# Attention weights out of PSUM by two engines: ScalarE one bank, VectorE the other, in a hybrid decoder step

## Chip, cores and metric

The kernel runs on one core of a Trainium2 chip. The metric is the device time of one execution in microseconds (us), as the median of several runs. A clock of 1.00 in the profile is the higher of TensorE's two levels, 2.4 GHz.

## What is computed

One layer over a prompt of 2048 + 16 positions and 8 sample rows. The input projection feeds a convolution branch and a sparse attention branch. For each query the 256 best keys are chosen by an indexer; the kernel keeps this choice as a mask and then computes attention densely under it. The part that the change touches is this:

```python
logits = jnp.einsum('btngd,btknd->btngk', qg, k_sel).astype(jnp.float32) * (HEAD_DIM ** -0.5)
logits = logits + bias.astype(jnp.float32)
logits = jnp.where(valid[:, :, None, None, :], logits, -jnp.inf)
p = jax.nn.softmax(logits, axis=-1)
o = jnp.einsum('btngk,btknd->btngd', p.astype(v_sel.dtype), v_sel)
...
mix = jnp.concatenate([conv_y * jax.nn.silu(gc), attn_o * jax.nn.silu(ga)], axis=-1)
return mix @ w_out
```

There are 8 heads of 64 in 2 key groups, so head j of the first group and head j + 4 are worked on together: these are the two "sides" of a step.

## The kernel before

The program runs in stages: norm and keys, projection and choice of keys (to about 830 us), attention with the convolution woven in (`attend_and_convolve`, about 830 to 1407 us), and the output projection (`mix_out`, 1412 us to the end). Only the third stage is touched.

In it the queries are cut into 17 tiles of 128, taken from the last (16) down to 0. A tile has four steps p, one for each pair of heads; the last tile, with 16 rows, has one. Tile i sees i + 1 blocks of 128 keys. Each engine has its own program, written out by hand, with semaphores between them. A step goes through these:

- **Logits** (TensorE, lines 1761 and 1762): q times the keys into one of two PSUM banks `psU`, in pieces of up to 512 columns; first the pieces of side 0, then of side 1. `take_u` waits until VectorE has emptied the bank two pieces back.
- **Sums** (VectorE, line 1660): logits plus mask or band (`bm`, made by GpSimd) into `L`, with the maximum of the piece. After a side's pieces line 1665 makes its negated maximum `nm`. A piece that crosses the start of the band is two operations.
- **Exponential** (ScalarE, `exps`, line 1514): one for each side, in place in `L`, with the row sum.
- **Transposes** (TensorE, line 1772): the weights turned, in groups of up to 4 blocks for both sides (8 transposes), into one of two PSUM buffers `psT` of 1024 columns, two banks each.
- **Copy** (ScalarE, `evac`, line 1487): the whole group from `psT` to `pts`, up to 1024 columns in one instruction. `take_pt` and the products wait for it.
- **Products** (TensorE, line 1788): the values times `pts`, summed over the blocks in `psO`. In the profile each matrix product of 32-bit floats counts as two instructions, so a full group is 16 rows.

The number of groups by tile is 4 for tiles 15 to 12, 3 for 11 to 8, 2 for 7 to 4 and 1 for 3 to 0, and they hold 4, 3, 2 or 1 blocks. TensorE runs one step ahead with the logits; its order in step p is:

```python
if more:
    logits(p + 1, 0, 2)
transposes(p, *gs[0])
if more > 2:
    logits(p + 1, 2, 4)
if len(gs) > 1:
    transposes(p, *gs[1])
...
for e, g in enumerate(gs):
    products(p, *g)
    if e == 0 and more > 6:
        logits(p + 1, 6, more)
    if e + 2 < len(gs):
        transposes(p, *gs[e + 2])
```

So what VectorE does in its round p + 1 (the sums of step p + 1) runs beside TensorE's step p. After the sums a round of VectorE may hold: `invert` after a tile's last step (reciprocal and copy, lines 1637 and 1639; TensorE transposes them, line 1868), `finish` of a tile one round later (two multiplications of 512 columns), the additions of the convolution (20 jobs in rounds 3 to 17), and the norm of the convolution: `sums`, `subtract_mean`, `square_sums` and `normalise`, each 1024 columns, in rounds 18 to 47, of which two rounds of each three hold two. The first sum of a tile waits for GpSimd's band.

Of the kernel before, what the change touches and what calls it, by code (L numbers as in the profile page):

```python
# [19 lines left out]
P = 128  # L20
# [1117 lines left out]
def attend_and_convolve(nc, t, mem):  # L1138
# [45 lines left out]
    with ExitStack() as ctx:  # L1184
# [70 lines left out]
        pe_u, dve_u = sem("pe_u"), sem("dve_u")  # L1255
        pe_pt, act_pt, pe_pv = sem("pe_pt"), sem("act_pt"), sem("pe_pv")
        nm_ready, exp_done, ri_ready, bm_ready, tile_done = sem("nm_ready"), sem("exp_done"), sem("ri_ready"), sem("bm_ready"), sem("tile_done")
# [9 lines left out]
        last_conv = lambda q: pt_no["C", (q + 1) * PER_Q - 1] + 1  # L1267

        act_copies = lambda job: 1 + sum(1 for j in ptjobs[:pt_no[job]] if j[0] != "C")

# [211 lines left out]
        def _(act):  # L1482
# [34 lines left out]
            for p, (i, j) in enumerate(pairs):  # L1517
                for e, (b, k) in enumerate(groups(p)):
                    job = ("T", p, b, k)
                    n = t_no[job]  # L1520
                    act.wait_ge(pe_pv, NS + 1 + max(0, n - 1))
                    m = sides(p) * k * P
                    evac(job, pts[:, n % 2, 0:m], PT[:, pt_no[job] % 2, 0:m])
                    if e == 0 and len(groups(p)) > 2 and p + 1 < NP_:
                        exps(p + 1, 0)
# [33 lines left out]
        def _(dve):  # L1559
# [16 lines left out]
            def sample_out():  # L1576
                dve.wait_ge(pe_pv, NS + 1)
                for side in range(2):
                    rows = slice(64 * side, 64 * side + 64)
                    V.tensor_copy(som[rows, :, :], OT[rows, 0, 0:NS * NH].rearrange("p (b g h) -> p g h b", b=NS, g=2)[:, side])  # L1580
                dr().then_inc(som_done, 1)

            def convolved(e, q, a, k):
# [57 lines left out]
            for p, (i, j) in enumerate(pairs):  # L1641
# [4 lines left out]
                if p >= 2:  # L1646
                    dve.wait_ge(pe_pv, pv_after(p - 2))
                for side in range(sides(p)):
                    head, b = (j + 4 * side if p else 0), (2 * p + side) % 4
                    m = 0  # L1650
                    for a, k in bank_pieces(i):
# [6 lines left out]
                        for x0, x1, far in spans:  # L1658
# [3 lines left out]
                            m += 1  # L1662
                        last.then_inc(dve_u, 1)
                    dr()
                    V.tensor_reduce(nm[:, b:b + 1], mx[:, b, 0:m], AX.X, ALU.max, negate=True).then_inc(nm_ready, 1)  # L1665
                if p == 0:
                    sample_out()
# [18 lines left out]
                if p == 0:  # L1686
                    dve.wait_ge(exp_done, 1)
                    V.reciprocal(ri[:, 0, 0:1], es[:, 0, GRP - 1:GRP])
                    dr()
                    V.tensor_scalar(L0[:, 0:LP], L0[:, 0:LP], ri[:, 0, 0:1], None, ALU.mult).then_inc(ri_ready, 1)  # L1690
            dve.wait_ge(exp_done, sides_before(NP_))
            invert(NT - 1)
# [3 lines left out]
        def _(pe):  # L1696
# [10 lines left out]
            def take_pt(job):  # L1707
                n = pt_no[job]
                if n >= 2:
# [3 lines left out]
                    else:  # L1713
                        pe.wait_ge(act_pt, act_copies(back))
                return PT[:, n % 2]
            pe.wait_ge(pg_in, 16 * 2 * hp)
# [47 lines left out]
            def transposes(p, b, k):  # L1764
                pt = take_pt(("T", p, b, k))
                for side in range(sides(p)):
# [4 lines left out]
                    for e in range(k):  # L1771
                        last = T.transpose(pt[:, (side * k + e) * P:(side * k + e + 1) * P],  # L1772
                                           Lrow((2 * p + side) % 4, (b + e) * P, (b + e + 1) * P), ident)
                last.then_inc(pe_pt, 1)

            def products(p, b, k):
                i, j = pairs[p]
                job = ("T", p, b, k)
                pe.wait_ge(act_pt, act_copies(job))
                for e in range(k):  # L1780
                    rows = min(P, width(i) - (b + e) * P)
                    for side in range(2):
                        if p == 0:
# [5 lines left out]
                                        vs[0:rows, b + e, 64 * side:64 * side + 64],  # L1789
                                        pts[0:rows, t_no[job] % 2, (side * k + e) * P:(side * k + e + 1) * P],  # L1790
                                        start=(b + e == 0), stop=(b + e == nblk(i) - 1))
# [508 lines left out]
```

## Time and profile before

| | |
|---|---|
| median of 3 runs | 1612.57 us (1610.35 to 1618.23) |
| profiled execution | 1615.44 us |
| its span | 1613.7 us |
| mean granted clock of TensorE | 0.964 |
| busy: TensorE matmul, weight load | 1455.1 us (90%), 1276.2 us (79%) |
| busy: VectorE, ScalarE, GpSimd | 1010.9 us (63%), 681.1 us (42%), 400.5 us (25%) |
| chain that ended last | from 1412 us on, nearly all TensorE in line 2171 (output projection) |

PE is TensorE's matmuls and PEld its weight loads, DVE is VectorE, ACT ScalarE, POOL GpSimd. A row of the timeline gives the start, the duration, the engine, the line, the tiles and in brackets how long the engine had been idle and what ended that. The chain of waits goes back only to 1412 us, since that stage starts from loads of what attention has written; how long attention takes is read from its own stretches and waits. "issue" in brackets is idle time that no wait in the profile explains.

### The profile page before, as it was taken

To read this page: it belongs to the slowest core of one execution; us is meant where nothing else is said; L and a number is where in the kernel's file an instruction comes from. 1 tells how busy PE (TensorE), PEld (TensorE's weight loads), DVE (VectorE), ACT (ScalarE), POOL (GpSimd) and SP (SyncE) were. 2 spreads that over 40 slices of the span, in tenths; PEclk is the share of its full clock that TensorE was granted. 3 is DMA by queue.
4 is the path that set the end of the run, shared out by engine and by line. 5 is a ranking of instruction groups with operands and counts; after the bars stand their busy time and mean duration, and the time that the engine had idled before them with its cause. 6 is when DMAs were issued, how large, how long until landed. Compare 5 with 4: busy or idle time off the path is not lost. (4 is left out here: it accounts for less than half of the span.)

```text
span 1613.7 us, 27718 instructions
## 1 busy us (share of the span) xinstructions
PE 1455.1 (90%) x10518; PEld 1276.2 (79%) x10518; DVE 1010.9 (63%) x2128; ACT 681.1 (42%) x1108; POOL 400.5 (25%) x264
## 2 busy tenths in 40 slices
PE   5798996997998978999979999999998888689998
PEld 5686896996998967999957888877777766468886
DVE  3342798888999888888843455455766665543322
ACT  4444522225221235223212655556566656563331
POOL 2112132450212750331222101111222342122220
PEclk9998998999999999999986999999999999899999
DMA  7742156130338450312457152351111215475542
GB/s 229 237 126 54 30 110 141 51 111 1 94 85 279 123 155 1 103 52 79 127 152 181 39 121 48 74 120 36 36 54 47 90 57 151 117 182 170 161 157 98
DMA packets 183097, 172.69 MB, mean 107 GB/s; under 512 B 58700, under 2 KB 155092, under 8 KB 182444
## 3 DMA queue, kind: packets, MB, share of 16 engines
q1 hardware_dynamic: 176956, 155.01, 35.1%
q10 hardware_dynamic: 5496, 14.85, 3.0%
q8 instruction: 84, 1.38, 0.4%
q0 software_dynamic: 512, 1.05, 0.2%
q14 instruction: 49, 0.40, 0.1%
HBM read 109.35 MB, written 58.19 MB: 104 GB/s over the span
## 5 line engine op out<-in xcount | busy, mean ns | idle before, releaser
L845 PE MATMUL psum<-xh,wh 128*128 128x384 f32 (+1 forms) x1040 | 344.0, 331 | 25.5 <-ACT hst L782 14.4
L845 PE MATMUL psum<-xh,wl 128*128 128x384 f32 (+1 forms) x1040 | 340.7, 328 | 0.0
L845 PE MATMUL psum<-xl,wh 128*128 128x384 f32 (+1 forms) x1040 | 340.7, 328 | 0.0
L1487 ACT ACTIVATE pts<-psT 128x768 f32<-128x768 f32 (+3 forms) x172 | 150.4, 875 | 218.3 <-PE psT L1772 193.4
L1660 DVE CUSTOM_DVE_ANT_0 L<-psU,mask 128x512 f32<-128x512 f32 (+3 forms) x260 | 148.1, 594 | 121.2 <-PE psU L1762 110.8
L845 PEld LDWEIGHTS psum<-xh,wh 128*128 128x128 f32 x1040 | 196.9, 189 | 28.2 <-ACT hst L782 17.0
L845 PEld LDWEIGHTS psum<-xl,wh 128*128 128x128 f32 x1040 | 197.0, 189 | 0.0
L845 PEld LDWEIGHTS psum<-xh,wl 128*128 128x128 f32 x1040 | 196.8, 189 | 0.0
L995 DVE TENSOR_SCALAR_CACHE_REDUCE hit<-big,T 128x1792 bf16<-128x1792 f32 (+8 forms) x120 | 184.6, 1538 | 11.7 <-issue 0.9
L693 POOL TENSOR_TENSOR wl<-uw,wh 128x1024 fp32r<-128x1024 f32 x44 | 121.5, 2762 | 276.0 <-ACT wh L730 276.0
L1788 PE MATMUL psO<-pts,vs 128*64 128x128 f32 x2176 | 154.3, 282 | 19.0 <-ACT pts L1487 17.9
L1514 ACT ACTIVATE L<-L,nm 128x1920 f32<-128x1920 f32 (+16 forms) x129 | 154.9, 1202 | 23.8 <-DVE nm L1665 23.6
L1788 PEld LDWEIGHTS psO<-pts,vs 128*64 128x64 f32 x2176 | 117.0, 137 | 52.7 <-ACT pts L1487 28.6
L1772 PE MATMUL psT<-cst,L 128*128 128x128 f32 x1105 | 152.9, 279 | 0.4 <-DVE L L1690 0.3
L1761 PE MATMUL psU<-keys,qt 128*128 128x512 f32 (+3 forms) x320 | 135.6, 425 | 15.8 <-DVE mx L1660 15.0
L1772 PEld LDWEIGHTS psT<-cst,L 128*128 128x128 f32 x1105 | 128.1, 143 | 17.9 <-issue 6.7
L1762 PE MATMUL psU<-iqs,qt 128*128 128x512 f32 (+3 forms) x320 | 116.1, 372 | 0.0
L2103 DVE TENSOR_TENSOR res<-psO,xr 128x1024 f32<-128x1024 f32 x17 | 20.8, 1225 | 129.4 <-PE psO L2171 129.4
L1761 PEld LDWEIGHTS psU<-keys,qt 128*128 128x128 f32 x320 | 61.4, 192 | 44.7 <-DVE mx L1660 29.4
L2171 PE MATMUL psO<-woh,fh 128*128 128x512 f32 x272 | 84.9, 394 | 11.4 <-DVE fl L2103 8.8
L855 PE MATMUL psum<-keys,iqs 128*128 128x512 f32 (+4 forms) x172 | 69.7, 407 | 27.2 <-ACT uw L791 20.9
L791 ACT ACTIVATE uw<-psum 128x1024 f32<-128x1024 f32 (+6 forms) x100 | 76.7, 807 | 40.9 <-DVE big L944 24.7
(274 smaller groups left out, 2409.9 us busy)
## 6 DMA issues: line engine op xcount, KB each, us to landing
uw<-in_w_in SPq DMA_DIRECT2D x28, 512.0 KB
uw<-in_w_in SPq DMA_DIRECT2D x32, 256.0 KB
qt<-d_q SPq DMA_DIRECT2D x16, 512.0 KB, 4.5
xst<-in_x_prompt SPq DMA_DIRECT2D x15, 512.0 KB, 3.9
xr<-in_x_prompt SPq DMA_DIRECT2D x15, 512.0 KB, 4.5
out_y_prompt<-fin SPq DMA_DIRECT2D x15, 512.0 KB, 3.0
gate<-d_ga SPq DMA_DIRECT2D x17, 256.0 KB, 4.6
d_mix<-mix SPq DMA_DIRECT2D x17, 256.0 KB, 2.2
```

What stands on the lines that cost most here:

```text
L693: nc.gpsimd.tensor_tensor(out=wl[:, n % 2], in0=wst[:, n % 2], in1=wh[:, n % 2].bitcast(f32), op=ALU.subtract).then_inc(w_lo, 1)
L791: nc.scalar.activation(r[:, m % 2, 0:job[4]], u[:, 0:job[4]], ACT.Relu).then_inc(act_job, 1)
L845: last = nc.tensor.matmul(u[:, 0:k * P], a[:, w % 2, cc, :], x[:, s0:s0 + k, cc, :], start=(cc == 0 and e == 0), stop=(cc == KC - 1 and e ...
L995: V.tensor_scalar(hit[:, 0:width(i)], sc[c], at[:, c:c + 1] if len(at.shape) == 2 else at[:, c], 0.0, ALU.is_ge, ALU.add, accum_out=into[: ...
L1487: A.activation(out, src, ACT.Copy).then_inc(act_pt, 1)
L1514: A.activation(Lrow(b, 0, width(i)), Lrow(b, 0, width(i)), ACT.Exp, bias=nm[:, b:b + 1], accum_out=es[:, n % 2, j % GRP + 4 * side:j % GRP ...
L1660: last = V.tensor_tensor_reduce(out=Lrow(b, x0, x1), in0=u[:, x0 - a:x1 - a], in1=in1, scale=1.0, scalar=3 * NEG, op0=ALU.add, op1=ALU.max ...
L1761: T.matmul(u[:, 0:k], q, kh[:, side, a:a + k], start=True, stop=False)
L1762: T.matmul(u[:, 0:k], q, kl[:, side, a:a + k], start=False, stop=True).then_inc(pe_u, 1)
L1772: last = T.transpose(pt[:, (side * k + e) * P:(side * k + e + 1) * P], Lrow((2 * p + side) % 4, (b + e) * P, (b + e + 1) * P), ident)
L1788: last = T.matmul(OT[64 * side:64 * side + 64, tile_no[i] % 2, j * P:(j + 1) * P], vs[0:rows, b + e, 64 * side:64 * side + 64], pts[0:rows ...
L2171: last = T.matmul(O[:, s, h * 512:(h + 1) * 512], a[:, n % FS, c, :], b[:, c, h * 512:(h + 1) * 512], start=(c == W_ORDER[0] and e == 0), ...
```

## The change

The turned weights are laid with side 1 always at column 512 of the buffer, so that side 0 lies in one bank and side 1 in the other. ScalarE's copy takes side 0 alone, in the place where it took both. A new function `second_side` of VectorE copies side 1, and a new semaphore `dve_pt` counts it; the products and the reuse of a `psT` buffer wait for both engines. In VectorE's round p the copies of step p - 1 are laid so: the first group's after the second piece of logits, the second group's after the fourth, each only where a further piece follows, and all that are left after the round's last maximum, ahead of `invert`, `finish` and the convolution's work. Step 0 has one side and stays with ScalarE.

```diff
--- before.py
+++ after.py
@@ -1253,7 +1253,7 @@
         m_in = [sem(f"m_in{s}") for s in range(2)]
         g_in = [sem(f"g_in{s}") for s in range(2)]
         pe_u, dve_u = sem("pe_u"), sem("dve_u")
-        pe_pt, act_pt, pe_pv = sem("pe_pt"), sem("act_pt"), sem("pe_pv")
+        pe_pt, act_pt, pe_pv, dve_pt = sem("pe_pt"), sem("act_pt"), sem("pe_pv"), sem("dve_pt")
         nm_ready, exp_done, ri_ready, bm_ready, tile_done = sem("nm_ready"), sem("exp_done"), sem("ri_ready"), sem("bm_ready"), sem("tile_done")
         mix_out = [sem(f"mix_out{s}") for s in range(2)]
         rel_done, m16_done, s_neg, s_exp, s_norm = sem("rel_done"), sem("m16_done"), sem("s_neg"), sem("s_exp"), sem("s_norm")
@@ -1266,6 +1266,7 @@
         yn_done = sem("yn_done")
         last_conv = lambda q: pt_no["C", (q + 1) * PER_Q - 1] + 1
 
+        second_no = lambda job: t_no[job] + 1 - len(groups(0))
         act_copies = lambda job: 1 + sum(1 for j in ptjobs[:pt_no[job]] if j[0] != "C")
 
         def norm_windows(k, at):
@@ -1519,8 +1520,7 @@
                     job = ("T", p, b, k)
                     n = t_no[job]
                     act.wait_ge(pe_pv, NS + 1 + max(0, n - 1))
-                    m = sides(p) * k * P
-                    evac(job, pts[:, n % 2, 0:m], PT[:, pt_no[job] % 2, 0:m])
+                    evac(job, pts[:, n % 2, 0:k * P], PT[:, pt_no[job] % 2, 0:k * P])
                     if e == 0 and len(groups(p)) > 2 and p + 1 < NP_:
                         exps(p + 1, 0)
                 if p + 1 < NP_:
@@ -1580,6 +1580,15 @@
                     V.tensor_copy(som[rows, :, :], OT[rows, 0, 0:NS * NH].rearrange("p (b g h) -> p g h b", b=NS, g=2)[:, side])
                 dr().then_inc(som_done, 1)
 
+            def second_side(p, g):
+
+                b, k = groups(p)[g]
+                job = ("T", p, b, k)
+                n = t_no[job]
+                dve.wait_ge(pe_pt, pt_no[job] + 1)
+                dve.wait_ge(pe_pv, NS + 1 + max(0, n - 1))
+                V.tensor_copy(pts[:, n % 2, 4 * P:(4 + k) * P], PT[:, pt_no[job] % 2, 4 * P:(4 + k) * P]).then_inc(dve_pt, 1)
+
             def convolved(e, q, a, k):
 
                 c, pt = slice(q * QA + a, q * QA + a + k), PT[:, pt_no["C", e] % 2]
@@ -1645,6 +1654,8 @@
                     dve.wait_ge(bm_ready, n + 1)
                 if p >= 2:
                     dve.wait_ge(pe_pv, pv_after(p - 2))
+                made, emptied = 0, 0
+                turns = len(groups(p - 1)) if p >= 2 else 0
                 for side in range(sides(p)):
                     head, b = (j + 4 * side if p else 0), (2 * p + side) % 4
                     m = 0
@@ -1661,8 +1672,14 @@
                                                           scale=1.0, scalar=3 * NEG, op0=ALU.add, op1=ALU.max, accum_out=mx[:, b, m:m + 1])
                             m += 1
                         last.then_inc(dve_u, 1)
+                        made += 1
+                        if made in (2, 4) and emptied < min(turns, made // 2) and made < len(u_pieces(p)):
+                            second_side(p - 1, emptied)
+                            emptied += 1
                     dr()
                     V.tensor_reduce(nm[:, b:b + 1], mx[:, b, 0:m], AX.X, ALU.max, negate=True).then_inc(nm_ready, 1)
+                for g in range(emptied, turns):
+                    second_side(p - 1, g)
                 if p == 0:
                     sample_out()
                 if p >= 2 and pairs[p - 1][1] == GRP - 1:
@@ -1688,6 +1705,8 @@
                     V.reciprocal(ri[:, 0, 0:1], es[:, 0, GRP - 1:GRP])
                     dr()
                     V.tensor_scalar(L0[:, 0:LP], L0[:, 0:LP], ri[:, 0, 0:1], None, ALU.mult).then_inc(ri_ready, 1)
+            for g in range(len(groups(NP_ - 1))):
+                second_side(NP_ - 1, g)
             dve.wait_ge(exp_done, sides_before(NP_))
             invert(NT - 1)
             finish(NT - 1)
@@ -1712,6 +1731,8 @@
                         pe.wait_ge(conv_out, back[1] + 1)
                     else:
                         pe.wait_ge(act_pt, act_copies(back))
+                        if back[0] == "T" and back[1]:
+                            pe.wait_ge(dve_pt, second_no(back))
                 return PT[:, n % 2]
             pe.wait_ge(pg_in, 16 * 2 * hp)
             S = take_u(("S", 0))
@@ -1769,7 +1790,7 @@
                         if p == 0:
                             pe.wait_ge(ri_ready, 1)
                     for e in range(k):
-                        last = T.transpose(pt[:, (side * k + e) * P:(side * k + e + 1) * P],
+                        last = T.transpose(pt[:, (4 * side + e) * P:(4 * side + e + 1) * P],
                                            Lrow((2 * p + side) % 4, (b + e) * P, (b + e + 1) * P), ident)
                 last.then_inc(pe_pt, 1)
 
@@ -1777,6 +1798,8 @@
                 i, j = pairs[p]
                 job = ("T", p, b, k)
                 pe.wait_ge(act_pt, act_copies(job))
+                if p:
+                    pe.wait_ge(dve_pt, second_no(job))
                 for e in range(k):
                     rows = min(P, width(i) - (b + e) * P)
                     for side in range(2):
@@ -1787,7 +1810,7 @@
                             continue
                         last = T.matmul(OT[64 * side:64 * side + 64, tile_no[i] % 2, j * P:(j + 1) * P],
                                         vs[0:rows, b + e, 64 * side:64 * side + 64],
-                                        pts[0:rows, t_no[job] % 2, (side * k + e) * P:(side * k + e + 1) * P],
+                                        pts[0:rows, t_no[job] % 2, (4 * side + e) * P:(4 * side + e + 1) * P],
                                         start=(b + e == 0), stop=(b + e == nblk(i) - 1))
                 last.then_inc(pe_pv, 1)
             def convolve(e, q, a, k):
```

In the orders below `ISA L,mx` is a sum, `ISA mx` the reading of its maximum, `[waits ...]` the semaphores.

VectorE, the round that follows a step of tile 7 (sums of tile 7 or 6, two groups to copy), before, from the last part of side 0's sums:

```order
L1660 ISA L,mx<-psU,bm 128x256
L1660 ISA mx 128x1
L1665 TENSOR_REDUCE nm<-mx 128x1
L1660 ISA L,mx<-psU,mask 128x512 [waits pe_u]
L1660 ISA mx 128x1
L1660 ISA L,mx<-psU,mask 128x256 [waits pe_u]
L1660 ISA mx 128x1
L1660 ISA L,mx<-psU,bm 128x256
L1660 ISA mx 128x1
L1665 TENSOR_REDUCE nm<-mx 128x1
```

and in the change:

```order
L1671 ISA L,mx<-psU,bm 128x256
L1671 ISA mx 128x1
L1590 COPY pts<-psT 128x512 [waits pe_pv,pe_pt]
L1680 TENSOR_REDUCE nm<-mx 128x1
L1671 ISA L,mx<-psU,mask 128x512 [waits pe_u]
L1671 ISA mx 128x1
L1671 ISA L,mx<-psU,mask 128x256 [waits pe_u]
L1671 ISA mx 128x1
L1671 ISA L,mx<-psU,bm 128x256
L1671 ISA mx 128x1
L1680 TENSOR_REDUCE nm<-mx 128x1
L1590 COPY pts<-psT 128x512 [waits pe_pv,pe_pt]
```

One copy now stands between side 0's sums and its maximum, the other behind side 1's maximum.

VectorE, a round of tile 3 (one group to copy), in the change:

```order
L1671 ISA L,mx<-psU,bm 128x256
L1671 ISA mx 128x1
L1680 TENSOR_REDUCE nm<-mx 128x1
L1671 ISA L,mx<-psU,mask 128x256 [waits pe_u]
L1671 ISA mx 128x1
L1671 ISA L,mx<-psU,bm 128x256
L1671 ISA mx 128x1
L1680 TENSOR_REDUCE nm<-mx 128x1
L1590 COPY pts<-psT 128x512 [waits pe_pv,pe_pt]
```

Before, the same rows stood there without the COPY; it is the last of the round's first part.

TensorE, products and transposes of a step of tile 11, before:

```order
L1788 MATMUL psO<-pts,vs 64x128 [waits act_pt]
L1788 MATMUL psO<-pts,vs 64x128 x7
L1772 MATMUL psT<-cst,L 128x128 [waits act_pt]
L1772 MATMUL psT<-cst,L 128x128 x7
L1788 MATMUL psO<-pts,vs 64x128 [waits act_pt]
L1788 MATMUL psO<-pts,vs 64x128 x7
```

and in the change:

```order
L1811 MATMUL psO<-pts,vs 64x128 [waits dve_pt,act_pt]
L1811 MATMUL psO<-pts,vs 64x128 x7
L1793 MATMUL psT<-cst,L 128x128 [waits dve_pt,act_pt]
L1793 MATMUL psT<-cst,L 128x128 x7
L1811 MATMUL psO<-pts,vs 64x128 [waits dve_pt,act_pt]
L1811 MATMUL psO<-pts,vs 64x128 x7
```

Nothing moved on TensorE; each group waits for one more semaphore. ScalarE's instructions stand where they stood, with half the columns.

## Rows read from the trace of the kernel before

**Rows 1.** Busy time by stretch: us, PE, PEld, DVE, ACT, POOL, clock, DMA, GB/s
```profile
893.00:1109.00 216.00, 214.58 (x2709) 175.24 (x2708) 110.76 (x374) 121.74 (x136) 22.95 (x8) 1.00 0.32 75
1109.00:1250.00 141.00, 132.41 (x1196) 106.99 (x1197) 91.19 (x284) 88.58 (x125) 40.01 (x22) 0.98 0.16 49
1250.00:1356.00 106.00, 92.59 (x832) 75.84 (x831) 66.68 (x236) 66.91 (x121) 36.39 (x22) 0.97 0.27 82
1356.00:1407.00 51.00, 36.45 (x317) 28.30 (x316) 26.80 (x134) 29.84 (x80) 11.81 (x8) 0.96 0.60 152
```

**Rows 2.** Waits, 890 to 1412 us: total, times, longest; last row 1356 to 1407
```profile
PEld psU L1761 <- DVE mx L1660: 29.2, 59, 5.7
...
PEld psO L1788 <- ACT pts L1487: 28.6, 60, 1.7
...
DVE L L1660 <- POOL bm L1446: 6.6, 2, 3.9
...
PE psO L1788 <- ACT pts L1487: 14.3, 16, 1.5
```

**Rows 3.** ScalarE's groups by shape, 890 to 1412 us: busy, mean ns, idle before
```profile
L1487 ACT ACTIVATE pts<-psT 128x1024 f32<-128x1024 f32 x79 | 80.8, 1022 | 111.0 <-PE psT L1772 111.0
...
L1487 ACT ACTIVATE pts<-psT 128x768 f32<-128x768 f32 x68 | 54.9, 808 | 57.1 <-PE psT L1772 57.1
...
L1487 ACT ACTIVATE rb<-psT 128x512 f32<-128x512 f32 x16 | 9.5, 595 | 7.1 <-PE psT L1868 7.0
```

**Rows 4.** VectorE's prices: one copy of line 1565, then groups by shape
```profile
L1565 DVE COPY big<-psU x1: 684/684/684, 851.3 to 851.3; 64x513 f32<-64x513 f32 x1
...
L1660 DVE CUSTOM_DVE_ANT_0 L<-psU,mask 128x384 f32<-128x384 f32 x24 | 13.4, 557 | 13.2 <-PE psU L1762 13.2
...
L1562 DVE TENSOR_TENSOR mix<-psO,rb 128x512 f32<-128x512 f32 x15 | 10.4, 692 | 1.1
...
L1562 DVE TENSOR_TENSOR big<-big,rs 128x1024 f32<-128x1024 f32 x8 | 9.8, 1221 | 9.2 <-POOL rs L1467 9.0
...
L1639 DVE COPY big<-ri 128x512 f32<-128x512 f32 x16 | 6.8, 427 | 1.2
```

**Rows 5.** Timeline, a step of tile 14: start us, us, what
```profile
971.08 0.69 DVE L1660 CUSTOM_DVE_ANT_0 L<-psU,mask 128x512 f32<-128x512 f32 x1 [0.20 <-PE psU L1762]
...
971.90 0.42 DVE L1660 CUSTOM_DVE_ANT_0 L<-psU,bm 128x256 f32<-128x256 f32 x1
...
972.49 0.19 PEld L1761 LDWEIGHTS psU<-keys,qt 128*128 128x128 f32 x1
```

**Rows 6.** Timeline, a step of tile 11
```profile
1125.46 1.35 DVE L1562 TENSOR_TENSOR big<-big,mean 128x1152 f32<-128x1152 f32 x1
...
1127.70 0.85 PEld L1788 LDWEIGHTS psO<-pts,vs 128*64 128x64 f32 x16 [0.39 <-ACT pts L1487]
...
1129.98 0.69 DVE L1660 CUSTOM_DVE_ANT_0 L<-psU,mask 128x512 f32<-128x512 f32 x1 [3.17 <-PE psU L1762]
```

**Rows 7.** Timeline, a step of tile 7
```profile
1266.49 0.69 DVE L1660 CUSTOM_DVE_ANT_0 L<-psU,mask 128x512 f32<-128x512 f32 x1
...
1267.93 1.02 ACT L1487 ACTIVATE pts<-psT 128x1024 f32<-128x1024 f32 x1 [0.83 <-PE psT L1772]
...
1267.97 0.15 DVE L1665 TENSOR_REDUCE nm<-mx 128x1 f32<-128x3 f32 x1
...
1269.01 0.85 PEld L1788 LDWEIGHTS psO<-pts,vs 128*64 128x64 f32 x16 [0.39 <-ACT pts L1487]
```

**Rows 8.** Timeline, a turn after tile 4 and a step of tile 2
```profile
1355.45 0.42 PEld L1868 LDWEIGHTS psT<-cst,big 128*128 128x128 f32 x4 [1.17 <-DVE big L1639]
...
1378.67 0.81 ACT L1487 ACTIVATE pts<-psT 128x768 f32<-128x768 f32 x1 [1.48 <-PE psT L1772]
...
1379.26 0.16 DVE L1665 TENSOR_REDUCE nm<-mx 128x1 f32<-128x2 f32 x1
...
1379.54 0.63 PEld L1788 LDWEIGHTS psO<-pts,vs 128*64 128x64 f32 x12 [1.20 <-ACT pts L1487]
```

## Prediction

> **What bounds the kernel now.** I read the stretches first. The change touches only the attention part, 893 to 1407 us. The first row [rows 1] is the stage of tiles 15 to 12: TensorE is busy 214.6 of 216 us, so only TensorE's own work counts there. In the next three stages it is busy 94%, 87% and 71%, and VectorE 65%, 63% and 53%: neither is full, so what matters is who waits for whom inside a step. The waits come next [rows 2]: TensorE's weight loads stood 28.6 us for ScalarE's copy of the turned weights in 60 places, and 29.2 us for VectorE's sums of logits in 59. Both engines end waits of TensorE, by about the same total, and the change shortens one engine's list and lengthens the other's. In the last stage alone the matmuls stood 14.3 us for the copy, once in each of the 16 steps [rows 2].
>
> **The prices.** ScalarE takes 1.022 us for 1024 columns, 0.808 for 768 and 0.595 for 512 [rows 3]; by these, 384 take 0.49 and 256 take 0.38. So ScalarE saves 0.43 us on a full group, 0.32 on one of three blocks, 0.2 on smaller ones. By the blocks of each tile there are 160 groups of weights: 80 full, 68 of three blocks, 8 of two, 4 of one. ScalarE gets back 34 + 22 + 2 = 58 us, none of it in itself on the path. VectorE gets 160 copies. One copy out of PSUM is in the trace: 0.684 us for 513 columns; the sums, which also read PSUM, take 0.557 for 384, and the product out of PSUM that ends a tile takes 0.692 for 512. A copy of 512 out of SBUF takes 0.427 [rows 4]. I take 0.68, 0.56, 0.42 and 0.29 by the PSUM rows, 0.07 less where the next operation follows at once, and keep 0.43 as the lower bound. VectorE thus gets some 85 us more. What of it TensorE feels depends on its place, kind of step by kind of step.
>
> *Tiles 15 to 12 (16 steps, four groups).* The first copy stands behind the second sum. The third sum, at 971.08, then starts 0.3 us later, the fourth, whose last part begins at 971.90 [rows 5], ends 0.3 later, and the fifth logits, whose weights were loaded at 972.49, must wait for it: slack 0.15, loss about 0.2. The second copy holds the next sums back by 0.5 us and the following exponential by 0.9, and both have nearly that much cover in the transposes and products that stand ahead of their readers. Back comes the gap of under 0.2 before the last product. Net 0.17 x 16 = 2.8 us; bounds 0 and 0.5 a step, 0 to 8.
>
> *Tiles 11 to 8 (16 steps, three groups).* Before the last product TensorE stands 0.39 us [rows 6]. The same kind of gap is 0.17 where nothing is missing, so 0.22 comes back. The fourth sum again comes 0.1 to 0.2 late. Net -0.08 x 16 = -1.2 us; bounds -3.5 and +3.
>
> *Tiles 7 to 4 (16 steps, two groups).* The copy of the first group comes ahead of the maximum of the first side, so the third sum, at 1266.49, starts 0.46 late and the last maximum ends at 1268.55 instead of 1268.12. Only then does VectorE copy the second group: 1268.6 to 1269.24. ScalarE's own half would be there at 1268.53, and before it had both at 1268.95; the product that started at 1269.01 [rows 7] starts at 1269.30. Loss 0.28 x 16 = 4.5 us. With the copy at 0.43 it would be a gain of 0.2 a step, -3.4.
>
> *Tiles 3 to 0 (16 steps, one group).* All sums and both maxima stand ahead of the copy. In a step of tile 2 the last maximum starts at 1379.26, the copy can start at 1379.40 and ends at 1379.96; the product started at 1379.54 [rows 8]. Loss 0.48. The same rule at the other steps (the last maximum's start, plus 0.13, plus one copy, against the product's start) gives 1.9, 1.5, 1.8 and 2.0 us for the four tiles: 7.2 in all, or 0.45 a step. With 0.43 it is 4.
>
> *Wait for the band.* VectorE's first sum of a tile waits for GpSimd's band, 6.6 us in two places [rows 2], and the copies of the step before now stand behind it. For tile 3 the two copies of tile 4 come ahead of the reciprocal, whose reader TensorE already stood 1.17 us for VectorE at 1355.45 [rows 8]: 0.9 more. The other place is in the 7.2.
>
> *Norm work of the convolution.* In 16 steps of tiles 11 to 4 VectorE has a pair of operations of 1.22 us each after its sums, and in four of these also the end of a tile, 2 x 0.69 [rows 4]. These now stand behind the step's last copy, which can't start before the last transposes end. In the step at 1126 VectorE was free for them from 1125.46, and the next sum started at 1129.98 after 3.17 us of idle time [rows 6]: room for 4.5. The last product at 1127.70 was released by a copy of 1.02, so the transposes ended near 1126.6; VectorE's half would end near 1127.3 and leave 2.6. A pair just fits. A pair and a tile's end overshoot by 1.3, less the 0.3 or 0.4 that a first sum can be late, and more in the shorter steps of tile 6 and below; in tiles 5 and 4 the room is some 1.5, and a pair alone overshoots by 0.8. I count four steps at 1.1 and two at 0.8: 6 us; bounds 0 and 15.
>
> TensorE gets a second semaphore to wait for at transposes and products. The reciprocals' transposes already wait for two and show the same 0.17 us as the others: nothing, bound 2 us. SyncE's and GpSimd's queues are not touched; GpSimd's band waits for a tile's end and moves with the steps. Nothing after 1407 us changes: it starts from the last product.
>
> **Sum:** 2.8 - 1.2 + 4.5 + 7.2 + 0.9 + 6 = 20.2 us. The profiled execution took 1615.44 us (span 1613.70), 2.9 above the median of the three runs, so it becomes 1635.6, and the median 1612.57 becomes **1632.8 us**.
>
> **The rivals.** Half a per cent, 8 us, is about what a measurement of this kernel can tell from no change.
>
> *Halves side by side (faster).* VectorE is idle more than a third of each stage [rows 1] and could take its bank at the moment ScalarE takes the other. Then every product waits only for one half: 0.22 x 16 in three-group steps, 0.22 x 16 in two-group steps, and 0.43, 0.32, 0.22 and 0.2 in four steps each of the last stage, 4.7: together 11.7, or 1601 us. It needs VectorE to be past its sums when the transposes end; in [rows 7, 8] it still has a maximum to make at, or less than 0.3 us before, the time ScalarE starts. The Trainium skill (PSUM: Partial Sum Buffer) says that ScalarE and VectorE reach PSUM in parallel at full bandwidth as long as they are in different banks; that rule speaks for this case and not for the sum above, which asks when VectorE comes to its copy. Chance 0.07.
>
> *Cover holds (no change).* The copy is as quick as the one out of SBUF, or the slack of the first three stages swallows what it costs: two-group steps gain 3.4, the last stage loses 4, the rest is nothing; or the copy costs 0.68 and only the last stage shows, +7. Time 1612 to 1620. Against it the row of 0.684. Chance 0.20.
>
> *VectorE becomes the pacemaker (much slower).* If every one of the 16 steps with a pair pays both of its copies in full, 16 x 1.2 instead of 6, the sum is 33 us: 1646. For it: 29.2 us of waits for VectorE exist already. Against it: most of these steps have 3 us idle. It decides where the work after the last copy exceeds 2.6 us. Chance 0.15.
>
> *My forecast,* +9 to +28 us: 0.58. That the split doesn't happen can be excluded: the order shows 160 copies.
>
> **The numbers.** Likeliest 1632.8. The range leaves out the faster rival and the far end of the slowest one: 1612 to 1648. Faster 0.07; within half a per cent 0.21; slower 0.72.
>
> **What would show it.** ScalarE's copies at 0.60 and 0.49 us and ScalarE 58 us less busy; VectorE's 160 copies at 0.68 and 0.56 and 85 us more; waits of the products now for VectorE's copy, most in the last stage, where a product starts some 0.13 us plus one copy after the last maximum begins; waits of the logits for the sums up from 29 us. The stages [rows 1] longer by 3, 2, 8 and 7 us. I am wrong if the copy takes about 0.43, if the two-group steps get shorter, or if VectorE's idle time after norm work is still over 1 us in most steps.

## Result and profile after

The change makes the kernel **slower by 1.0%**: 1629.7 us median of 4 runs (1629.21 to 1632.06) against 1613.63 for the kernel before on the same chip, ratio 1.0098 (95% interval 1.0075 to 1.0121), that is 15.8 us (12 to 20). The forecast was 20.2 us and 1632.8.

The page of the kernel after, busy time of each engine:

```profile
PE 1459.1 (90%) x10518; PEld 1280.0 (79%) x10518; DVE 1094.2 (67%) x2288; ACT 625.2 (38%) x1108; POOL 400.1 (25%) x264
```

ScalarE is busy 55.9 us less, VectorE 83.3 us more, in 160 more instructions. The copies by shape, 890 to 1425 us, ScalarE's and then VectorE's:

```profile
L1488 ACT ACTIVATE pts<-psT 128x512 f32<-128x512 f32 x79 | 46.9, 593 | 119.8 <-PE psT L1793 119.8
L1488 ACT ACTIVATE pts<-psT 128x384 f32<-128x384 f32 x68 | 33.0, 486 | 71.8 <-PE psT L1793 71.8
```

```profile
L1590 DVE COPY pts<-psT 128x512 f32<-128x512 f32 x79 | 54.4, 689 | 8.4 <-PE psT L1793 7.8 <-issue 0.6
L1590 DVE COPY pts<-psT 128x384 f32<-128x384 f32 x68 | 37.8, 556 | 19.3 <-PE psT L1793 18.7 <-PE psO L1811 0.6
L1590 DVE COPY pts<-psT 128x256 f32<-128x256 f32 x8 | 3.4, 424 | 0.0
```

VectorE takes 689 ns for what ScalarE takes 593 ns for, and the idle time at the end of each row says who is late: ScalarE stood 119.8 us for the transposes ahead of its full halves, VectorE 7.8. VectorE's copy is hardly ever early. The waits of the whole stretch, 890 to 1426 us (total, times, longest), answer to [rows 2]:

```profile
PEld psU L1782 <- DVE mx L1671: 37.2, 72, 4.4
PE psO L1811 <- DVE pts L1590: 30.5, 31, 2.9
...
PEld psO L1811 <- ACT pts L1488: 19.3, 16, 1.8
```

And the same view for the last stage alone, 1361 to 1422 us:

```profile
PE psO L1811 <- DVE pts L1590: 22.1, 15, 2.9
```

There the matmuls stand 22.1 us for VectorE's copy, where 14.3 us stood for ScalarE's [rows 2]. One step of tile 2, the same as in [rows 8], shows how:

```profile
1388.88 0.49 ACT L1488 ACTIVATE pts<-psT 128x384 f32<-128x384 f32 x1 [2.24 <-PE psT L1793]
...
1389.46 0.15 DVE L1680 TENSOR_REDUCE nm<-mx 128x1 f32<-128x2 f32 x1
1389.56 0.56 DVE L1590 COPY pts<-psT 128x384 f32<-128x384 f32 x1
...
1390.27 0.88 PE L1811 MATMUL psO<-pts,vs 128*64 128x128 f32 x12 [1.49 <-DVE pts L1590]
```

ScalarE has its half out at 1389.37. VectorE is busy with the sums and the maximum of the next step until it starts its own at 1389.56, ends at 1390.12, and the products start 0.15 us later. ScalarE's gain of 0.32 us in this step is lost behind an engine that comes 0.7 us late.

To place the time by stages I take from the timeline the moment when, after each tile's last step, TensorE loads the reciprocals to turn them. The distance of two such moments is one tile. Sums over tiles, worked out from these starts, for the kernels of this document (us; "clock" is TensorE's mean granted clock in tiles 3 to 0; "timed" is the ratio times 1613.6; the experiments e1 to e12 follow below):

| kernel | tiles 14-12 | 11-8 | 7-4 | 3-0 | clock | sum | timed against before |
|---|---|---|---|---|---|---|---|
| before | 156.6 | 152.1 | 106.0 | 50.8 | 0.97 | 465.6 | |
| after | 156.2 | 154.0 | 111.5 | 59.6 | 0.94 | 481.3 | +15.8 (12 to 20) |
| e1, split in tiles 3-0 | 156.5 | 150.5 | 105.4 | 58.2 | 0.97 | 470.5 | +7.7 (5.0 to 10.5) |
| e2, split in tiles 7-4 | 156.5 | 151.8 | 111.9 | 50.8 | 0.98 | 471.1 | +5.5 (2.3 to 8.7) |
| e3, split in tiles 15-8 | 156.2 | 152.3 | 105.1 | 50.9 | 0.99 | 464.5 | +0.3 (-2.9 to +3.5) |
| e4, copies earlier | 156.3 | 154.2 | 110.2 | 60.5 | 0.87 | 481.2 | +9.7 (6.3 to 12.9) |
| e5, and ahead of the band | 156.3 | 152.3 | 109.1 | 60.2 | 0.85 | 478.0 | +12.4 (9.4 to 15.5) |
| e6, chosen steps, early | 156.3 | 148.8 | 104.2 | 50.9 | 0.94 | 460.3 | -5.3 (-7.9 to -2.7) |
| e7, load alone | 161.9 | 153.0 | 110.3 | 56.5 | 0.88 | 481.8 | +19.4 (15.7 to 23.1) |
| e8, ScalarE makes both | 158.4 | 151.1 | 104.9 | 52.0 | 0.98 | 466.3 | +5.2 (3.1 to 7.4) |
| e9, load in tiles 15-8 | 161.9 | 153.6 | 104.3 | 51.4 | 0.96 | 471.4 | +12.4 (9.0 to 15.7) |
| e10, load in tiles 3-0 | 159.4 | 150.5 | 105.5 | 52.7 | 0.95 | 468.2 | +8.1 (4.5 to 11.6) |
| e11, chosen steps, late | 156.7 | 149.4 | 105.9 | 56.3 | 0.89 | 468.3 | +4.0 (1.9 to 6.0) |
| e12, load, layout kept | 159.1 | 151.3 | 109.4 | 52.9 | 0.96 | 473.0 | +16.8 (13.2 to 20.3) |

Each row is one profiled execution, and stages in which nothing was edited differ by up to 1.7 us between them (7-4 in before and e9), so a difference of 2 us in one stage is at the edge of what this table can say. The change: -0.3, +1.9, +5.4, +8.8.

Two columns hold more than the copies. In tiles 3 to 0 the clock differs: e4, e5, e7 and e11 ran there at 0.85 to 0.89, so part of their time is slower TensorE work. Only rows of nearly the same clock, as before, e1 and e12, can be set side by side there.

The other column is 11-8. Tile 8 took 35.7 to 36.1 us in before, e1, e2, e9 and e10, and 32.9 to 33.5 in all others, and this goes with one transfer: the mask that SyncE loads in this tile landed 5.9 to 6.4 us after its issue in the former, 4.4 to 4.9 in the latter. GpSimd makes a band from the mask and then the deviations `rs`; VectorE's norm work waits for `rs`, and behind it stand the sums for which TensorE waits. In the kernel before:

```profile
1232.43 1.05 POOL L1438 TENSOR_SCALAR mask<-mask 128x1024 bf16<-128x1024 bf16 x1 [16.65 <-DMA mask<-d_mask]
...
1239.71 1.23 DVE L1562 TENSOR_TENSOR big<-big,rs 128x1024 f32<-128x1024 f32 x1 [3.72 <-POOL rs L1467]
```

In e12, where VectorE has only more to do, tile 8 is 3.1 us shorter than before and VectorE's wait for `rs` 1.19 us, so these 3 us are no gain of a shared copy. What makes the transfer short in one kernel and long in another is not shown. Without tile 8, the change took 120.5 us in tiles 11 to 9 against 116.2 before: +4.4, where the column says +1.9.

### The profile page after: what moved, and what is told of

Read it like the earlier page. It is cut to its first block and busy times, and to the rows that moved or that the text cites. A ratio compares the mean times of both kernels' runs of the same rounds, so it can differ in the third digit from the quotient of the medians.

```text
span 1628.2 us, 28267 instructions
## 1 busy us (share of the span) xinstructions
PE 1459.1 (90%) x10518; PEld 1280.0 (79%) x10518; DVE 1094.2 (67%) x2288; ACT 625.2 (38%) x1108; POOL 400.1 (25%) x264
## 5 line engine op out<-in xcount | busy, mean ns | idle before, releaser
L1488 ACT ACTIVATE pts<-psT 128x512 f32<-128x512 f32 (+4 forms) x172 | 92.1, 536 | 243.8 <-PE psT L1793 221.3
L1811 PE MATMUL psO<-pts,vs 128*64 128x128 f32 x2176 | 151.8, 282 | 31.0 <-DVE pts L1590 30.5
L1811 PEld LDWEIGHTS psO<-pts,vs 128*64 128x64 f32 x2176 | 119.6, 139 | 59.6 <-issue 37.5
L1590 DVE COPY pts<-psT 128x384 f32<-128x384 f32 (+3 forms) x160 | 97.3, 609 | 29.2 <-PE psT L1793 28.0
L1782 PEld LDWEIGHTS psU<-keys,qt 128*128 128x128 f32 x320 | 62.0, 194 | 53.0 <-DVE mx L1671 37.2
```

Of the source, the lines that this page charges most:

```text
L1488: A.activation(out, src, ACT.Copy).then_inc(act_pt, 1)
L1590: V.tensor_copy(pts[:, n % 2, 4 * P:(4 + k) * P], PT[:, pt_no[job] % 2, 4 * P:(4 + k) * P]).then_inc(dve_pt, 1)
L1782: T.matmul(u[:, 0:k], q, kh[:, side, a:a + k], start=True, stop=False)
L1811: last = T.matmul(OT[64 * side:64 * side + 64, tile_no[i] % 2, j * P:(j + 1) * P], vs[0:rows, b + e, 64 * side:64 * side + 64], pts[0:rows ...
```

## Experiments

**Which stage pays (e1, e2, e3).** The split is bound to a condition on the tile; elsewhere ScalarE copies both sides at once as before.

```diff
+        split = lambda p, e: p > 0 and (pairs[p][0] <= 3)
...
-                    evac(job, pts[:, n % 2, 0:k * P], PT[:, pt_no[job] % 2, 0:k * P])
+                    m = k * P if split_job(job) else sides(p) * k * P
+                    evac(job, pts[:, n % 2, 0:m], PT[:, pt_no[job] % 2, 0:m])
```

In e2 the condition is `4 <= pairs[p][0] <= 7`, in e3 `pairs[p][0] >= 8`.

> VectorE copies side 1 only for tiles 3 to 0 (one group a step), ScalarE copies everything else as before. If the loss is VectorE's copy standing behind both maxima of a one-group step: +8 us against the kernel before, the attention stage after 1356 us longer by 8 to 9 and nothing else moved. If the loss is spread (VectorE's load as such), it follows the share of the copies, 16 of 160: +1 to 2 us.

> VectorE copies side 1 only for tiles 7 to 4 (two groups a step). By place of the copies: +5 us (products of the second group 0.3 us later in 16 steps, and norm work behind the last copy in a few). By share of the copies (32 of 160): +3 us. By halves side by side: -3.5 us.

> VectorE copies side 1 only for tiles 15 to 8 (three and four groups). By place: +1 to +2 us, 0 in tiles 15 to 12 and the rest in tiles 10 to 8, where norm work comes behind the last copy. By share of the copies (112 of 160): +11 us. Sum of this, the small and the middle tiles: +16 us if the losses are local to their steps.

Measured: e1 1621.73 us, ratio 1.0048 (1.0031 to 1.0065); e2 1621.4 us, 1.0034 (1.0014 to 1.0054); e3 1613.91 us, 1.0002 (0.9982 to 1.0022). All three as expected. The interval of e2 also holds the +3 us that a share of the copies would give; e1 (7.7 instead of 1 to 2) and e3 (0.3 instead of 11) exclude it. The three ratios add up to 0.84% against 0.98% for all: the parts are nearly independent. Half of the loss comes from the 16 steps of tiles 3 to 0, which hold a tenth of the copies; the 112 copies of tiles 15 to 8 cost nothing that can be measured in the whole (in e3's trace tiles 11 to 9 took 2.8 us more and tile 8 2.7 less). What a copy costs goes with its place, not with its length.

**Copies earlier (e4) and ahead of the band (e5).** In a one-group step the copy is laid behind the first side's sums, in two-group steps the second copy behind the third piece. In e5, where a tile's first round follows a one-group step, it also stands ahead of the wait for GpSimd's band.

```diff
-        due = lambda g, G, R: 2 * g + 2 if g < 2 else 99
+        due = lambda g, G, R: 1 if G == 1 else (2, 3)[g] if G == 2 else 2 * g + 2 if g < 2 else 99
```

```diff
+                if turns == 1 and p == first_step(n):
+                    second_side(p - 1, 0)
+                    emptied = 1
                 if p == first_step(n):
                     dve.wait_ge(bm_ready, n + 1)
```

> The whole change, but VectorE's copy of a one-group step stands after the first side's sums (ahead of the second side's), and the second group's copy of a two-group step after the third sum instead of behind the last maximum. By place of the copies: the last stage gains 0.4 us a step against before instead of losing 0.5 (-6 instead of +8.7), tiles 7 to 4 lose 2 instead of 5: total 1611 to 1615 us, 15 to 19 us below the changed kernel. If VectorE's load as such counts, nothing moves: 1629 us.

> e4_early, and in a tile's first round of VectorE after a one-group step the copy stands ahead of the wait for GpSimd's band, not behind it. In e4_early one product stood 5.1 us for a copy that stood behind a wait of 5.3 us for the band. If that place is the reason why e4_early fell short of its forecast: 4 to 5 us faster than e4_early, +5 us against the kernel before. If the band itself bounds these rounds (the sums wait for it in any case and the next step follows from them): within 1.5 us of e4_early.

Both missed: 1624.9 us, 1.006 (1.0039 to 1.008), and 1627.57 us, 1.0077 (1.0058 to 1.0096). In e4 the second step of tile 2 did get shorter, 3.17 us from product to product against 3.38 before. But the last stage as a whole was 60.5. One place in the timeline of e4:

```profile
1379.26 0.29 DVE L1672 CUSTOM_DVE_ANT_0 L<-psU,mask 128x128 f32<-128x128 f32 x1 [5.33 <-POOL bm L1448]
...
1379.82 0.69 DVE L1591 COPY pts<-psT 128x512 f32<-128x512 f32 x1
...
1380.66 1.98 PE L1812 MATMUL psO<-pts,vs 128*64 128x128 f32 x16 [4.88 <-DVE pts L1591]
```

VectorE waits 5.33 us for the band, the copy of the step before stands behind that wait, and the products behind the copy. I took this wait for the cause and removed it in e5. The last stage stayed at 60.2, since another wait took its place. The product at 1371.93 in e5 waits 0.87 us for its copy instead of 4.88, but the reciprocals of the finished tile stand behind the new tile's first sums in VectorE's order, and these wait for the band. TensorE stands for the reciprocals instead:

```profile
1377.31 1.11 PE L1895 MATMUL psT<-cst,big 128*128 128x128 f32 x4 [4.29 <-DVE big L1649]
```

So the band bounds this place, the second branch of e5's expectation. The mask for it landed 14.6 us (e4) and 13.6 us (e5) after tile 4's turn, against 10.3 before. The rest is the clock: TensorE's busy time in tiles 3 to 0 is 41.6 us in e4 and 41.0 in e5, against 36.3 before.

**Only where VectorE has nothing but sums (e6), and the same at the change's places (e11).** All groups of tiles 15 to 11; below, only those steps beside whose copies VectorE's round holds no norm work, no turn and no tile's end, which leaves 96 of 160 copies.

```diff
+        split = lambda p, e: p > 0 and ((pairs[p][0] >= 11 or not (p + 1 in [SQ_STEP[k] for k in range(9)] or p + 1 in TURN_STEP or p + 1 in SUM_STEP) and not (pairs[p][1] in (GRP - 1, 0))))
```

In e11 the copies are at the change's own places (`due` as in the change).

> VectorE copies side 1 for all groups of tiles 15 to 11, and below only for steps whose round of VectorE holds the sums alone (no tile's turn or end, no norm work), with the early places of e4_early. By my theory nothing is queued behind or ahead of these copies that matters: -2 to -6 us against the kernel before (0.2 to 0.4 us in some 15 steps, and the gap before the last product in tile 11). If each copy on VectorE costs something wherever it stands: +1 to +5 us.

> The selected steps of e6 (tiles 15 to 11 all; below only steps beside whose copies VectorE's round holds sums alone) with the copies at the change's own places. If the selection alone removed the loss, and the earlier places gave the rest: about +2 to +5 us against the kernel before, that is 7 to 10 more than e6. If the places do not matter: within 2 us of e6, -3 to -7.

Measured: e6 **1609.66 us, 0.9967 (0.9951 to 0.9983)**, faster than both kernels; e11 1616.55 us, 1.0025 (1.0012 to 1.0037). Both as expected. So neither the early place in all steps (e4) nor the chosen steps at the late places (e11) gains in the time; both together do. Two steps of tile 2 in e6:

```profile
1369.59 0.56 DVE L1595 COPY pts<-psT 128x384 f32<-128x384 f32 x1 [0.27 <-PE psT L1801]
1369.65 0.49 ACT L1492 ACTIVATE pts<-psT 128x384 f32<-128x384 f32 x1 [1.50 <-PE psT L1801]
...
1370.29 0.88 PE L1819 MATMUL psO<-pts,vs 128*64 128x128 f32 x12 [0.74 <-DVE pts L1595]
...
1373.46 0.88 PE L1819 MATMUL psO<-pts,vs 128*64 128x128 f32 x12 [0.74 <-DVE pts L1595]
```

Here VectorE waits 0.27 us for the transposes, not they for it, and the two engines work side by side for 0.49 us at the same durations as alone. The product waits 0.74 us instead of 0.96, and the first of the two steps takes 3.17 us, where its counterpart before took 3.38. The Trainium skill (PSUM — Partial Sum Buffer, the specifications) says that the two engines read PSUM in parallel at full rate if their banks differ; the trace agrees, 0.56 and 0.49 us.

But this gain is small in the stages. Tiles 3 to 1 took 41.2 us against 42.1 before; tile 0 took 1.0 more, with the clock at half for its last 5.9 us (before 3.4), and the stage is as long as before. Of the 5.3 us by which e6's sum is shorter, 3.1 are tile 8, which is as short in e12. So the gain of e6 as a whole is measured, and that it comes from copies side by side is not shown. The early places differ from the change's own only in steps of one or two groups: e11 took 149.4 us in tiles 11 to 8, e6 148.8. They part in tiles 3 to 0, 56.3 against 50.9, and there e11 also ran at the lower clock.

**VectorE's time by itself (e7, e9, e10, e12).** The kernel before, in which VectorE makes a reduction over as many columns as the change copies, at the same places. Its result is not used, nobody waits for it, and ScalarE goes on copying everything. In the trace it takes 679 ns for 512 columns and 545 for 384, nearly the copy's time.

```diff
+            def load(p, g):
+                k = groups(p)[g][1]
+                x = (t_no[("T", p) + groups(p)[g]]) % 16
+                V.tensor_reduce(scr[:, x:x + 1], mem.cst[:, 0:k * P], AX.X, ALU.max)
```

> The kernel before, with a reduction of as many columns on VectorE (512 columns about 0.68 us, result unused) at each of the 160 places where the change has a copy; nobody waits for it and it waits for nobody. ScalarE copies both sides as before. If the loss is mainly that products wait for a copy that stands late in VectorE's order: +2 to +4 us (norm work and turns of tiles pushed back). If VectorE's added 85 us are what costs: +13 to +16 us, as in the change.

This was a miss for my own theory: 1633.84 us, 1.012 (1.0097 to 1.0143), 19 us, more than the change. A step of tile 14 in e7:

```profile
960.16 0.68 DVE L1587 TENSOR_REDUCE scr<-cst 128x1 f32<-128x512 f32 x1
...
960.92 0.16 DVE L1677 TENSOR_REDUCE nm<-mx 128x1 f32<-128x5 f32 x1
...
961.11 1.90 ACT L1515 ACTIVATE L<-L,nm 128x1920 f32<-128x1920 f32 x1 [1.62 <-DVE nm L1677]
...
963.01 2.05 ACT L1488 ACTIVATE pts<-psT 128x1024 f32<-128x1024 f32 x2
...
964.07 0.85 PEld L1802 LDWEIGHTS psO<-pts,vs 128*64 128x64 f32 x16 [0.36 <-ACT pts L1488]
```

The load stands ahead of a maximum, the exponential waits 1.62 us for that maximum, ScalarE's two full copies come behind the exponential, and the product waits for them. In this step extra time on VectorE reaches TensorE by way of ScalarE. Then the load was cut to stages:

> The kernel before, plus VectorE reductions (results unused, nobody waits for them) of as many columns as its copies have in the change, at the same places, in tiles 15 to 8 alone. The load in all tiles gave +19 us. If VectorE's time costs mainly through the exponentials of four-group steps (a maximum 0.7 us later, ScalarE's full copies later), most of it is here: +8 to +12 us. If it costs only where VectorE is late behind its last maximum (tiles 7 to 0), this gives +1 to +4. The same tiles in the change cost nothing, so what is measured here is what ScalarE's shorter copies pay back.

> The same load in tiles 3 to 0 alone (16 reductions, behind the last maximum of each round; products go on waiting for ScalarE's whole copy). If the +7.7 us of the split in these tiles is the product's wait for a late copy, the load alone gives 0 to +2. If it is VectorE's time, +6 to +8.

Measured: e9 1624.43 us, 1.0077 (1.0056 to 1.0097), where the same tiles cost nothing in the change (e3); e10 1621.41 us, 1.005 (1.0028 to 1.0072). But e10's tiles 14 to 12 took 159.4 us with no load in them. The matrix products by shape, 860 to 1420 us, gave it away, of the kernel before:

```profile
L1801 PE MATMUL psT<-uw,ht 64*32 64x73 f32 x1024 | 34.5, 299 | 0.0
```

and of e10:

```profile
L1817 PE MATMUL psT<-uw,ht 64*32 64x73 f32 x1024 | 38.2, 316 | 0.0
```

The small result tensor had pushed `ht` and all that lies behind it by 64 bytes, and the convolution's products took 3.7 us more. So the totals of e7, e9 and e10 hold that price, and the e10 expectation cannot be read from its total: its stage with load shows +1.9, in the lower of the two ranges that were forecast. The last run put the tensor behind all others.

> The load of e7 in all tiles again, but with its small result tensor allocated last, so that every other tensor keeps its address. In e7, e9 and e10 the convolution's products from ht took 316 ns instead of 299 (busy 38.2 instead of 34.5 us), also in stages without load, since ht lay 64 bytes further. If that is part of what e7 measured, the products are back at 299 ns and the total is 4 to 7 us lower: +12 to +15 us against the kernel before. If VectorE's time alone made the +19, it stays at +17 to +21. If VectorE's time costs little and layout was most of it, +2 to +6.

```profile
L1815 PE MATMUL psT<-uw,ht 64*32 64x73 f32 x1024 | 34.5, 299 | 0.0
```

The products are back at 299 ns and tiles 14 to 12 at 159.1 instead of 161.9. The total is 1629.93 us, 1.0104 (1.0082 to 1.0126): +16.8, above the 12 to 15 expected. VectorE's time alone, with no wait for a copy, costs about as much as the whole change. The one profiled execution (1626.38 us, the shortest but one of its kind: lowest 1625.88) has a span 11.0 us longer than that of the kernel before, and 7.4 of these lie in tiles 14 to 0. In tiles 3 to 0 its +2.1 lies in one place: tile 3 took 2.1 us more, where VectorE stood 4.03 us for the band instead of 2.63. Tiles 2 to 0 took 33.3 us against 33.2 before.

**ScalarE makes both halves (e8).** Layout and both semaphores of the change, two copies of half size by ScalarE, none by VectorE.

```diff
+                    if p:
+                        A.activation(pts[:, n % 2, 4 * P:(4 + k) * P], PT[:, pt_no[job] % 2, 4 * P:(4 + k) * P], ACT.Copy).then_inc(dve_pt, 1)
```

> The layout and both semaphores of the change, but ScalarE makes both copies, one after the other, and VectorE none. Two ScalarE copies of 512 out of PSUM in a row take 1.09 us where they stand together, against 1.02 for one of 1024. The copy is some 0.1 us later in every group, and TensorE waits for it once a step in the last 48 steps: +3 to +6 us if lateness of a copy goes straight into the time there, 0 to +1 if it is covered. It also holds the price of the second semaphore: more than +6 would put a price on it.

Measured: 1618.83 us, 1.0032 (1.0019 to 1.0046), as expected in size; its profiled execution shows +1.8 in tiles 14 to 12 and +1.8 in all tiles below but tile 8. The new layout, the second semaphore and the second copy's fixed part together cost 5.2 us; this bounds the first two from above.

## Why the prediction was right, and where it was not

**The prices.** Predicted 0.68, 0.56, 0.42 for VectorE's copies; measured 0.689, 0.556, 0.424. Predicted 0.595 and 0.49 for ScalarE's; measured 0.593 and 0.486. Busy time +85 and -58 predicted, +83.3 and -55.9 measured. The row of a copy out of PSUM [rows 4] was the right one to take: from 384 to 512 columns the copy grows by 133 ns, 1.04 ns a column, and the 427 ns of [rows 4] out of SBUF, which I kept as a bound, would have been wrong by 262 ns. The Trainium skill (VectorE: DVE Perf Modes, why PSUM operands drop a tier) says that a 32-bit operand in PSUM has only the slowest mode; by that rule 427 was no bound here, and the trace agrees.

**Tiles 3 to 0.** Forecast 7.2, measured +8.8 in the stage and +7.7 timed in e1. The rule (the last maximum's start, plus 0.13, plus one copy) gives 1389.46 + 0.13 + 0.56 = 1390.15 for the end of the copy in the step shown, and it ended at 1390.12. The mechanism is shown in tiles 2 to 0, at nearly the same clock: 33.2 us before, 33.3 with the load alone (e12), 38.3 with the split (e1). VectorE's time costs nothing there, and the late copy 5 us. In tile 3 the load adds 2.1 us by the wait for the band, the split of e1 2.2 and the change 3.4. The waits say the same: 22.1 us for VectorE's copy where 14.3 stood for ScalarE's [rows 2]. The sum counted too little for the start of the product: its loss of 0.48 in this step holds 0.06 us for it (1379.96 to 1379.54 is 0.42), and the product starts 0.15 us behind the copy's end. That is 0.09 a step, 1.4 us in 16 steps; 1.6 are missing. By tile, 3 to 0, the rule gave 1.9, 1.5, 1.8 and 2.0, and 3.4, 2.3, 1.8 and 1.3 were measured, so part of the agreement of the sum is luck.

**Tiles 7 to 4.** Forecast 4.5 for the second copy, 0.9 for the turn, and a part of the 6 for the norm work, 8 in the stage; measured +5.4, and +5.5 timed in e2. The products waited for VectorE's copy here in 15 places. The view of waits, 1252 to 1361 us:

```profile
PEld psU L1782 <- DVE mx L1671: 12.9, 17, 4.4
...
PE psO L1811 <- DVE pts L1590: 8.2, 15, 1.2
```

The sum was of the right size, its parts were not as I had them: the load alone, with no product waiting for VectorE, already gives +3.4 of the +5.4 (e12). By this, more of it is VectorE late with its sums and maxima, and less of it the late second copy, than the terms said; with 1.7 us between unedited executions of this stage the split of the 5.4 is rough.

**Norm work, and luck in tiles 11 to 8.** The forecast for this stage was 2 us with its part of the term of 6, and it grew by 1.9. That is two errors that cancel: tiles 11 to 9 grew by 4.4 and tile 8 fell by 2.5 with the transfer of the mask, which the prediction did not look at. The reason given against the slow rival, that most of these steps have 3 us idle, was wrong. Of the 23 places in tiles 11 to 4 of the kernel before where norm work or a tile's end is followed by a sum, VectorE stood idle more than 2 us in five, and in nine not at all (under 0.1 us); I had generalised from one row [rows 6]. In the kernel after the same place reads:

```profile
1125.69 0.69 DVE L1590 COPY pts<-psT 128x512 f32<-128x512 f32 x1 [0.73 <-PE psT L1793]
1126.30 1.35 DVE L1562 TENSOR_TENSOR big<-big,mean 128x1152 f32<-128x1152 f32 x1
1128.46 0.69 DVE L1671 CUSTOM_DVE_ANT_0 L<-psU,mask 128x512 f32<-128x512 f32 x1 [0.81 <-PE psU L1783]
```

3.17 us of idle time became 0.81, and the places with none became 13. The copy started at 1125.69 and the norm work behind it still fitted here, as the working said. Elsewhere there was no room. That it did not cost 16 x 1.2 I put down to slack of the first sum, which no run shows by itself.

**Tiles 15 to 12: the step that failed.** Forecast +2.8, measured -0.3 in tiles 14 to 12, and 0.9 less in tile 15 from its first product to its turn (57.4 us, 58.3 before). I wrote that of ScalarE's 58 us none was in itself on the path, and that the fifth logits would lose 0.2 a step. The groups of TensorE's weight loads, 938 to 1095 us, in the kernel before and after:

```profile
L1788 PEld LDWEIGHTS psO<-pts,vs 128*64 128x64 f32 x680 | 36.1, 136 | 11.4 <-issue 8.4 <-ACT pts L1487 3.0
...
L1761 PEld LDWEIGHTS psU<-keys,qt 128*128 128x128 f32 x94 | 17.6, 187 | 10.1 <-DVE mx L1660 4.7 <-issue 2.5
```

```profile
L1811 PEld LDWEIGHTS psO<-pts,vs 128*64 128x64 f32 x686 | 36.8, 137 | 8.8 <-issue 8.3
...
L1782 PEld LDWEIGHTS psU<-keys,qt 128*128 128x128 f32 x94 | 17.6, 188 | 12.4 <-DVE mx L1671 6.1 <-issue 3.7
```

The logits did lose: their waits for VectorE grew from 4.7 to 6.1 us, and "issue" by 1.2. But the 3.0 us for which the products stood for ScalarE went to 0.5 at most. I had counted under 0.2 a step for that and set it against a larger loss. The load alone shows both halves apart: +2.5 without ScalarE's relief (e12), -0.3 with it.

**The wait of the logits.** Forecast "up from 29 us": 37.2 us in 72 places, from 29.2 in 59 [rows 2].

**Tests named.** The copy took 0.69 and not 0.43; two-group steps did not get shorter; VectorE's idle time after norm work or a tile's end was over 1 us in three of 23 places. None of the three signs of a wrong forecast came. The sum, 20.2, was too high by 4.4, of which 3.1 is the first stage and 2.6 tiles 7 to 4, less 1.6 in the last.

**What stays open.** The load alone costs 16.8 us timed; its trace is 11.0 longer than the one before. Of these 7.4 lie in tiles 14 to 0, 1.1 in tile 15, 1.0 ahead of it, and 1.6 behind the last turn, where nothing was edited and e5 and e7 to e11 took as long (208.8 to 209.1 us, 207.4 before). What is left of the 16.8 is in executions unlike the two profiled ones: e12's is 3.6 under its median, before's 1.3 over the median of e12's comparison. So the split of the change into VectorE's time and ScalarE's relief is shown by stage only, not for the total. What sets the length of the mask transfers, and with it how much of e6's gain is the split's, is open too.

## What to carry to other kernels

Work given to an engine that runs its program in order is worth its place in that order: side by side with the other engine it took 0.2 us off a step here, behind the last maximum it added 0.5, and it pushes everything behind it, such as the maxima that ScalarE's exponentials wait for. Read from the timeline whether the new helper is idle when the data comes, step by step, and split only there: e6, with 96 of 160 copies, took 5 us less than the kernel before, the split everywhere 16 more. Then look whether the gain lies in the steps that were edited; 3 of e6's 5 us lie in a tile that is as short under a load that can gain nothing. An experiment that adds a tensor should put it behind all others, and its products should be compared in stages that it does not touch.

## What the runs showed of the hardware that was not expected

Moving `ht` and the tensors behind it by 64 bytes in each partition made 1024 products that stream 73 columns from `ht` slower, 316 ns instead of 299 each and 3.7 us in all (e7, e9 and e10 against before and e12). In e10 nothing else in their stage was changed.

A mask transfer issued at the same point of tile 8, 12.4 to 12.8 us after the turn before it, took 4.4 to 4.9 us in nine kernels and 5.9 to 6.4 in five, and tile 8 differed by 3 us with it.

TensorE's clock fell behind one long stand. In e4, where the products stood 4.88 us for a copy up to 1380.66, the granted clock was 0.98 before and 0.58 after, near the lower of the two levels; busy time by stretch:

```profile
1366.00:1380.60 14.60, 7.62 (x68) 6.17 (x66) 7.20 (x29) 5.64 (x13) 4.58 (x2) 0.98 0.88 210
1380.60:1388.00 7.40, 6.60 (x43) 5.66 (x44) 3.60 (x20) 3.29 (x9) 0.00 (x0) 0.58 0.13 27
```

The 16 instructions of a full group took 1.98 us there, and 1.09 us at full clock in e7, so one late copy cost its wait and then slower products behind it. In tiles 3 to 0 the clock was 0.97 before and 0.87 in e4.
